# A two-layer streaming encoder step: order of one weight load and place of another

## Chip, cores and metric

The kernel runs on one core of a Trainium2 chip. The metric is the time of one execution in microseconds (us), as the median of several runs. The core has a matrix engine (TensorE, PE in the views; PEld is its weight load), VectorE (DVE), ScalarE (ACT), GpSimd (POOL) and SyncE (SP), which here only issues transfers (DMAs) and waits.

## What is computed

The reference runs one inference step of a two-layer encoder for a prompt of 2048 tokens and a sample of 64 tokens, with shared weights. Layer 0 joins latent attention and an mLSTM. Layer 1, which the change touches, is a gated DeltaNet:

```python
def gdn_mixer(h, conv_past, S0, w_in, w_conv, a_log, dt_bias, g_out, w_out):
    qkv, a, bb, z = split_cols(h @ w_in, IN_C_SIZES)          # 3072, 8, 8, 1024 columns
    xp = jnp.concatenate([conv_past.astype(dt), qkv], axis=1)
    conv = w_conv[0] * xp[:, 0:t]
    for j in range(1, CONV_W):
        conv = conv + w_conv[j] * xp[:, j:j + t]
    q, k, v = split_cols(jax.nn.silu(conv), (G_HEADS * G_DK, G_HEADS * G_DK, G_HEADS * G_DV))
    ...
    S1, os_ = lax.scan(gdn_chunk, S0.astype(jnp.float32), xs)
    o = from_chunks(os_).transpose(0, 2, 1, 3)
    o = rmsnorm(o, g_out).astype(dt).reshape(bsz, t, MIX_C) * jax.nn.silu(z)
    return (o @ w_out, xp[:, t:], S1.astype(dt))
```

After it come `x = x + gate * y` and a last RMSNorm with the weights `g_final`.

## The kernel before

All data is 32-bit floats. The program is a row of phases, each with its own buffers and a barrier behind it (`run`, L2829). Layer 1 has three of them.

`project_c` (from L1552, about 2271 to 3350 us) is the second input projection. Its weights `w_in` (1024 x 4112, 16.8 MB) stay on chip and come in seven column parts: six of 512 columns for q, k and v, and a last one of 1040 columns for a, b and the gate z. SP issues them in that order; before part j it waits until part j - 2 has landed (L1680 to L1683). Behind them, in the same instruction stream of SP, stand all stores of the phase: q and k blocks (`scratch_g_qT`, `scratch_g_kT`, L1696), token-major tiles (L1702) and gated z (L1688). The tiles of x come through GpSimd's queue, one at a time (`load_x`, L1713).

The order of work is one list, `work`, that every engine walks through (built from L1619 to L1655). An item is "norm" or "x" (normalise, transpose and scale one tile of x), "block" (one block of 128 columns of q, k or v for all tokens of a round: 8 products, then convolution and SiLU on the other engines), "turn" (transposing a block's result), "z" (512 columns of the gate for one tile) or "ab" (the 16 columns of a and b for one tile). Round 0 is the sample (one tile), rounds 1 to 4 are four prompt tiles each. Blocks 0 to 3 of round 0 run first, between the x tiles of round 1; then round 1 goes through its 24 blocks, with block b + 4 of round 0 behind block b. The list `rest` holds the z and ab items of the round (in round 1 those of round 0 too: three, then eight z and four ab). One of them is popped at each odd block (L1649), and what is left at the end of round 1 follows there. TensorE waits for a weight part in round 0 items only (L1747); for z and ab items of round 0 it is the last part.

ScalarE turns a z item with tanh (`d_tz`), VectorE finishes it (`d_zo`, L1892, L1895); all of them share three PSUM banks in turn with the blocks. VectorE also makes `d_sl`, the SiLU result (L1888), in two buffers: for the third it waits until the store of the first has landed.

`local` (from L2015, 3351 to 3547 us) is the state-free phase: for each of 17 tiles of 128 tokens the decays, the key and query scores, and the inverse of the diagonal 32 x 32 triangles by a solver on VectorE (`Solver`, L1904), four tiles per batch. SP's order for a tile t: load the solver's input of tile t - 1 (`l_B`, L1936), store the tile's scores (L2093 to L2099), load keys and queries of tile t + 3 (L2086, L2087). The first step of a batch on VectorE waits for the four `l_B` of that batch (L1985 on).

`recur` (from L2263, 3547 to the end) is the sequential part: for each tile the products with the state, the state's update, the norm, the gate and the output projection with `w_out` (L2533), which lags one tile. SP's loads at its start, in order: blocks, turned keys and queries, keys and values (`r_kv`) of tile 0, the solver's input, z of tile 0, the same of tile 1, then `w_out` (4.19 MB), two rows `gate` (each spread to 128 partitions), x of tile 0, z and x of tile 1, `g_fin` and the sample's state. GpSimd's order per tile: scale keys and values of the next tile (L2675, L2676), scale its z (L2678), then the power for the norm of the current tile (`r_ms`, L2701). VectorE's order: the norm's mix (L2773, L2776), then the copy of a 32 x 32 join into `r_TT` (L2732), for which TensorE waits before it goes on (L2512).

Of the kernel before, what the change touches and what calls it, by code (L numbers as in the profile page):

```python
# [25 lines left out]
P = 128  # L26
D = 1024
# [3 lines left out]
KD = D // P  # L31
NT = SEQ // P
NP = PAST // P
TS = NT
# [5 lines left out]
GH, GD, GC = 8, 128, 3072  # L40
# [1511 lines left out]
def project_c(nc, io, sc, K):  # L1552
# [4 lines left out]
    with ExitStack() as ctx:  # L1557
# [76 lines left out]
        for r in range(1, len(ROUNDS)):  # L1634
            for q in (0, 1) if r == 1 else (r,):
                rest += [Item("z", q, j, half) for j in range(len(ROUNDS[q])) for half in range(2)] + \
                        [Item("ab", q, j) for j in range(len(ROUNDS[q]))]
            for b in range(NB):
                put_block(r, b)
                if r == 1 and b + 4 < NB:  # L1640
                    put_block(0, b + 4)

                starts, ends = (range(19, 23), range(20, 24)) if r == 1 else (range(3, 19, 5), range(5, 21, 5))
                if r + 1 < len(ROUNDS) and b in ends:
                    work.append(Item("x", r + 1, ends.index(b)))
                if r + 1 < len(ROUNDS) and b in starts:
                    work.append(Item("norm", r + 1, starts.index(b)))
                if b % 2 == 1:
                    work.append(rest.pop(0))  # L1649
                if r == 1 and b == 22:  # L1650
                    work.append(Item("tails", 0))
            if r == 1 or r == len(ROUNDS) - 1:
                work += rest
                rest = []
# [22 lines left out]
        @block.sync  # L1677
        def _(sp):
            sp.dma_start(prow[:, :], io["state_gdn_conv"].rearrange("j (b p) -> (j b) p", p=P)).then_inc(past_in, 16)
            for j, (c0, c1) in enumerate(parts):  # L1680
                if j >= 2:
                    sp.wait_ge(w_sem[j - 2], 16)
                sp.dma_start(w_in[:, :, c0:c1], io["c_w_in"][:, c0:c1].rearrange("(k p) n -> p k n", p=P)).then_inc(w_sem[j], 16)  # L1683
            for w in work:
                if w.kind == "z":
# [329 lines left out]
def local(nc, io, sc, K):  # L2015


    with ExitStack() as ctx:
# [3 lines left out]
        def sem(name):  # L2022
            return nc.alloc_semaphore("l_" + name)
# [13 lines left out]
        bank = [ctx.enter_context(nc.psum_tensor(f"l_bank{i}", [P, 512], F32)) for i in range(8)]  # L2037
        filled = [sem(f"filled{b}") for b in range(8)]
        freed = [sem(f"freed{b}") for b in range(8)]
        par_d, par_a, own, decayed, masked, squared = (sem(n) for n in ("par_d", "par_a", "own", "decayed", "masked", "squared"))  # L2040
        kT_in, qT_in = ([sem(f"{n}_in{v}") for v in range(LOADS)] for n in ("kT", "qT"))
        st_aT, st_D, st_nA = ([sem(f"{n}{u}") for u in range(2)] for n in ("st_aT", "st_D", "st_nA"))
        const = {name: K["consts"][:, j, :] for j, name in enumerate(CONST_NAMES)}
# [36 lines left out]
        def _(sp):  # L2080
            def load(t):
                v = t % LOADS
                if t >= LOADS:
                    done(sp, "qk1", t - LOADS)
                    sp.wait_ge(squared, t - LOADS + 1)
                sp.dma_start(kT[v][:, :, :], sc["g_kT"][t]).then_inc(kT_in[v], 16)  # L2086
                sp.dma_start(qT[v][:, :, :], sc["g_qT"][t]).then_inc(qT_in[v], 16)  # L2087
# [15 lines left out]
            for t in range(TILES):  # L2103
                if t >= 1 and (t - 1) // 4 < SOLVED:
                    sp.wait_ge(st_D[(t - 1) % 2], 64 * ((t - 1) // 2 + 1))
                    solver.load(sp, sc["g_D"], (t - 1) // 4, (t - 1) % 4)
                store(t)
                if t + LOADS < TILES:
                    load(t + LOADS)
                if t >= 8 and t % 4 == 0 and t // 4 - 2 < SOLVED:  # L2110
                    solver.store(sp, sc["g_T"], sc["g_TTd"], t // 4 - 2)
            for u in range(2):
# [2 lines left out]
                sp.wait_ge(st_D[u], 64 * n)  # L2115
                sp.wait_ge(st_nA[u], 32 * n)
            solver.stored(sp, SOLVED - 1)

        @block.tensor
        def _(pe):  # L2120
# [142 lines left out]
def recur(nc, io, sc, K):  # L2263


    with ExitStack() as ctx:
        def sb(name, shape):
            return ctx.enter_context(nc.sbuf_tensor("r_" + name, shape, F32))

        def sem(name):  # L2270
            return nc.alloc_semaphore("r_" + name)

        GR = range(2)
        TILES = NT + 1
        w_out = sb("w_out", [P, KD, D])
        gate = sb("gate", [P, 2, D])
        g_fin = sb("g_fin", [P, D])
        kT, qT, TT, aT, z = ([sb(f"{n}{u}", [P, GH, P]) for u in range(2)] for n in ("kT", "qT", "TT", "aT", "z"))

        kv = [sb(f"kv{u}", [P, 2, GH, P]) for u in range(2)]  # L2280
        ke, vb = [m[:, 0] for m in kv], [m[:, 1] for m in kv]
        x = [sb(f"x{u}", [P, D]) for u in range(2)]
        S = [sb(f"S{s}", [P, GH, P]) for s in range(2)]
        Sd, R, U, o_sb, mix = (sb(n, [P, GH, P]) for n in ("Sd", "R", "U", "o", "mix"))
        mixT = sb("mixT", [P, KD, P])
        nA = [sb(f"nA{u}", [P, GH, P]) for u in range(2)]
# [11 lines left out]
        freed = [sem(f"freed{b}") for b in range(8)]  # L2298
        kT_in, qT_in, lv_in, aT_in, kv_in, z_in, x_in = (
            [sem(f"{n}_in{u}") for u in range(2)] for n in ("kT", "qT", "lv", "aT", "kv", "z", "x"))  # L2300
        (w_in, state_in, cleared, state_set, wk_ready, ke_ready, vb_ready, gz_ready, sd_ready, r_ready, squared, o_mean, o_rstd,
         scaled, mix_ready, y_gated, x2_ready, x2_squared, x2_mean, x2_rstd, y_ready, y_stored, states_stored) = (
            sem(n) for n in ("w_in", "state_in", "cleared", "state_set", "wk_ready", "ke_ready", "vb_ready", "gz_ready", "sd_ready",
                             "r_ready", "squared", "o_mean", "o_rstd", "scaled", "mix_ready", "y_gated", "x2_ready",
                             "x2_squared", "x2_mean", "x2_rstd", "y_ready", "y_stored", "states_stored"))
        ident = K["consts"][:, 0, :]
# [49 lines left out]
            return a.unsqueeze(2).broadcast_to([P, a.shape[1], m])  # L2356

        def state_is(eng, t, c):
            if t == TS:
                eng.wait_ge(state_in, 16)  # L2360
            elif t == 0:
                eng.wait_ge(state_set, 1)
            else:
                used(eng, f"dS{c}", t - 1)

        def which(t):
# [5 lines left out]
        def _(sp):  # L2372
# [53 lines left out]
            load_blocks(1)  # L2426
            load_turned(1)
            load_kv(1)
            sp.dma_start(w_out[:, :, :], io["c_w_out"].rearrange("(k p) n -> p k n", p=P)).then_inc(w_in, 16)
            for s in range(2):  # L2430
                sp.dma_start(gate[:, s, :], sc["gate"][s, 1, :].partition_broadcast(P)).then_inc(w_in, 16)
            load_x(0)
            load_z(1)
            load_x(1)
            sp.dma_start(g_fin[:, :], io["g_final"].partition_broadcast(P)).then_inc(w_in, 16)
            sp.dma_start(S[SAMPLE][:, :, :], io["state_gdn_S"].rearrange("h k v -> k h v")).then_inc(state_in, 16)
            for t in range(TILES):
                if t + 2 < TILES:
                    sp.wait_ge(r_ready, 2 * (t + 1))
# [24 lines left out]
        def _(pe):  # L2464
# [77 lines left out]
            for t in range(TILES):  # L2542
# [18 lines left out]
                pe.wait_ge(aT_in[u], 2 * got)  # L2561
                for c in GR:
                    products("AU", t, c, lambda h: aT[u][:, h, :], lambda h: U[:, h, :])
                if t == 1:
                    pe.wait_ge(w_in, 64)

                more = t + 1 < TILES
                if more:
# [139 lines left out]
        def _(dve):  # L2708
# [28 lines left out]
            for t in range(TILES):  # L2737
# [23 lines left out]
                for c in GR:  # L2761
                    o, free = take(dve, f"AU{c}", t)
                    used(dve, f"QS{c}", t)
                    nc.vector.tensor_tensor(o_sb[:, heads(c), :], o_sb[:, heads(c), :], view(o), ALU.add).then_inc(free, 1)
                if t == 1:
                    dve.wait_ge(w_in, 64)
                dve.wait_ge(squared, t + 1)
                nc.vector.scalar_tensor_tensor(ms[:, GH:2 * GH], ms[:, 0:GH], 1.0 / GD, K["eq"][:, t, :],
                                               ALU.mult, ALU.add).then_inc(o_mean, 1)
# [33 lines left out]
def build(nc, io):  # L2803
# [5 lines left out]
    with ExitStack() as ctx:  # L2809
# [15 lines left out]
        def keep(stack, shapes):  # L2825
            for name, shape in shapes.items():
                K[name] = stack.enter_context(nc.sbuf_tensor("k_" + name, shape, F32))
# [15 lines left out]
                K[n] = K[n][:, :]  # L2843
            run(setup, project_a, project_past, attend, mlstm)
        run(project_c)
        keep(ctx, {"gg": [P, T1, GH], "sx": [P, T1, 3, GH], "nk": [P, T1, GH], "bk": [P, T1, GH], "eq": [P, T1, GH]})
        run(local, recur)


# [35 lines left out]
```

## Time and profile before

| | |
|---|---|
| median of 3 runs | 4111.11 us (4103.36 to 4114.28) |
| profiled execution, its own time | 4113.93 us |
| its span, first to last instruction | 4112.3 us |
| TensorE busy | 3808.7 us, 93% of the span |
| VectorE, ScalarE, GpSimd busy | 40%, 27%, 9% |
| mean granted clock of TensorE | 0.943 of full |
| transfers | 362 MB, mean 88 GB/s |

One execution is shown by the hardware profiler. In a timeline row stand the start in us from the span's start, the duration in us, the engine, the line of the kernel, the operation with output and input, and how many were merged; in brackets the idle time of the engine ahead of it and what ended that. A line such as "L1763" belongs to the kernel printed above. The granted clock is 1.00 at 2.4 GHz and 0.50 at 1.2 GHz.

### The profile page before, as it was taken

The page shows a single profiled execution, that of the slowest core. Times are in us where ns is not written, and L with a number is a line of the kernel's source. Part 1 is how long each engine was busy: PE and PEld are TensorE (multiplying, and loading weights), DVE is VectorE, ACT ScalarE, POOL GpSimd, SP SyncE. Part 2 cuts the span into 40 slices and gives each one's busy share as a digit, 9 for nine tenths or more (in the row PEclk, how much of TensorE's full clock was granted, in tenths as well). Part 3 has the DMA queues.
Part 4 walks back from the last instruction along what each step waited for, and adds up shares of the span by engine and source line. Part 5 has one row for each costly group of instructions (what it writes and reads, how often), then busy time and mean ns, then how long its engine had stood idle before and what let it go on. Part 6 is the DMA issues. An engine that isn't in the chain of part 4 may idle for free. (4 is left out here: it accounts for less than half of the span.)

```text
span 4112.3 us, 46037 instructions
## 1 busy us (share of the span) xinstructions
PE 3808.7 (93%) x17396; PEld 2194.4 (53%) x17396; DVE 1655.3 (40%) x2919; ACT 1090.8 (27%) x2792; POOL 379.6 (9%) x558
## 2 busy tenths in 40 slices
PE   6999999999689999998998599999999988599998
PEld 2555555554345555555554355545444468566665
DVE  0222222222225555544444244334434338466654
ACT  1111122211024444432221222223231235222222
POOL 0000000000000000000000110000000001234332
PEclk9999999999858999997999699999999988699999
DMA  7211111111562000004321511111111137755552
GB/s 278 82 42 54 51 54 50 53 45 31 198 165 59 24 23 19 14 7 150 103 88 53 201 37 50 53 54 57 54 54 39 54 101 203 223 158 155 160 149 79
DMA packets 316465, 362.11 MB, mean 88 GB/s; under 512 B 111067, under 2 KB 236454, under 8 KB 314094
## 3 DMA queue, kind: packets, MB, share of 16 engines
q1 hardware_dynamic: 277770, 307.26, 24.6%
q0 software_dynamic: 7536, 26.09, 2.1%
q10 hardware_dynamic: 30964, 26.13, 2.1%
q8 instruction: 125, 2.05, 0.2%
q14 instruction: 70, 0.57, 0.0%
HBM read 231.42 MB, written 127.99 MB: 87 GB/s over the span
## 5 line engine op out<-in xcount | busy, mean ns | idle before, releaser
L396 PE MATMUL a_bank<-a_w_in,a_hT 128*128 128x512 f32 (+5 forms) x2176 | 780.4, 515 | 5.6 <-ACT a_qT L535 3.4
L1763 PE MATMUL d_bank<-d_hT,d_w_in 128*128 128x512 f32 (+1 forms) x1920 | 729.4, 537 | 5.9 <-ACT d_hT L1807 5.9
L396 PEld LDWEIGHTS a_bank<-a_w_in,a_hT 128*128 128x128 f32 (+1 forms) x2176 | 383.9, 188 | 375.1 <-issue 320.2
L1763 PEld LDWEIGHTS d_bank<-d_hT,d_w_in 128*128 128x128 f32 x1920 | 341.4, 196 | 358.0 <-issue 358.0
L890 PE MATMUL c_ps<-c_kT,c_q 96*128 96x512 f32 (+5 forms) x688 | 308.1, 583 | 16.8 <-DMA c_kT<-scratch_kT 9.7
L1769 PE MATMUL d_bank<-d_w_in,d_hT 128*128 128x512 f32 (+3 forms) x816 | 273.5, 485 | 0.0
L2533 PE MATMUL r_bank<-r_w_out,r_mixT 128*128 128x512 f32 (+1 forms) x544 | 247.5, 604 | 2.1 <-ACT r_mixT L2592 2.1
L1876 DVE SCALAR_TENSOR_TENSOR d_cv<-d_xb,k_wconv,d_cv 128x512 f32<-128x512 f32 (+1 forms) x360 | 237.0, 658 | 12.8
L1293 PE MATMUL m_bank<-m_w_out,m_mixT 128*128 128x512 f32 (+1 forms) x544 | 238.4, 596 | 0.7 <-ACT m_mixT L1381 0.7
L1874 DVE TENSOR_SCALAR d_cv<-d_xb,k_wconv 128x512 f32<-128x512 f32 (+1 forms) x120 | 53.0, 441 | 415.7 <-ACT d_xb L1818 404.8
L1021 DVE TENSOR_REDUCE c_part<-c_ps 128x1 f32<-128x1024 f32 (+9 forms) x144 | 137.7, 960 | 185.6 <-PE c_ps L890 183.2
L989 ACT ACTIVATE c_prob<-c_ps,c_negmax 128x1024 f32<-128x1024 f32 (+8 forms) x208 | 176.7, 851 | 131.7 <-DVE c_negmax L1025 86.1
L903 PE MATMUL c_pst<-k_consts,c_prob 128*128 128x128 f32 (+1 forms) x1160 | 200.7, 290 | 9.1 <-DVE c_probT L966 6.0
L925 PE MATMUL c_pso<-c_probT,c_v 128*64 128x128 f32 (+1 forms) x2320 | 206.5, 294 | 0.2 <-DVE c_probT L966 0.2
L890 PEld LDWEIGHTS c_ps<-c_kT,c_q 96*128 96x128 f32 (+1 forms) x688 | 125.9, 200 | 150.6 <-issue 134.2
L1769 PEld LDWEIGHTS d_bank<-d_w_in,d_hT 128*128 128x128 f32 (+1 forms) x816 | 134.2, 194 | 120.4 <-issue 120.1
L973 ACT ACTIVATE c_probT<-c_pst 128x512 f32<-128x512 f32 (+3 forms) x172 | 94.0, 547 | 323.6 <-PE c_pst L903 323.4
L903 PEld LDWEIGHTS c_pst<-k_consts,c_prob 128*128 128x128 f32 (+1 forms) x1160 | 135.4, 147 | 83.2 <-issue 53.2
L1293 PEld LDWEIGHTS m_bank<-m_w_out,m_mixT 128*128 128x128 f32 (+1 forms) x544 | 101.1, 188 | 125.8 <-issue 125.7
L2533 PEld LDWEIGHTS r_bank<-r_w_out,r_mixT 128*128 128x128 f32 (+1 forms) x544 | 98.2, 187 | 115.0 <-issue 110.5
L1818 ACT ACTIVATE d_xb<-d_bank 128x512 f32<-128x512 f32 (+1 forms) x120 | 62.6, 521 | 364.5 <-PE d_bank L1763 357.4
L1822 ACT ACTIVATE d_th<-d_cv 128x512 f32<-128x512 f32 (+1 forms) x120 | 66.6, 555 | 347.8 <-DVE d_cv L1876 347.8
(362 smaller groups left out, 4371.2 us busy)
## 6 DMA issues: line engine op xcount, KB each, us to landing
r_kv<-scratch_qkv SPq DMA_DIRECT2D x17, 1024.0 KB, 5.9
scratch_qkv<-d_ts SPq DMA_DIRECT2D x64, 256.0 KB, 2.3
p_wada<-in_a_w_ada SPq DMA_DIRECT2D x3, 4096.0 KB, 25.4
b_wada<-in_c_w_ada ACTq DMA_DIRECT2D x3, 4096.0 KB, 24.0
d_w_in<-in_c_w_in SPq DMA_DIRECT2D x6, 2048.0 KB, 12.9
l_kT<-scratch_g_kT SPq DMA_DIRECT2D x17, 512.0 KB, 5.6
l_qT<-scratch_g_qT SPq DMA_DIRECT2D x17, 512.0 KB, 6.2
r_kT<-scratch_g_kT SPq DMA_DIRECT2D x17, 512.0 KB, 8.1
```

The costliest lines, as they stand in the source:

```text
L396: mm = nc.tensor.matmul(o[:n, 0:w], hT[u][:, k, :n], w_in[:, k, c0:c0 + w], start=(k == 0), stop=(k == KD - 1))
L890: mm = nc.tensor.matmul(ps[:n, o:o + b - a], q[k % 2][:, h, :n], kT[:, h, col0[t] + a:col0[t] + b], start=True, stop=True)
L903: mm = nc.tensor.transpose(pst[c % 2][:w, j % 4, :n], prob[s % 2][:n, j * P:j * P + w], ident[:n, :n])
L925: mm = nc.tensor.matmul(pso[k % 2][u * DV:(u + 1) * DV, h0 // 2, :n], v[:w, col0[t] // P + j, (h0 + u) * DV:(h0 + u + 1) * DV], probT[(2 * ...
L973: return nc.scalar.activation(out, src, ACT.Copy)
L989: nc.scalar.activation(prob[s % 2][:n, c0:c1], ps[:n, o:o + c1 - c0], ACT.Exp, bias=negmax[:n, s % 2:s % 2 + 1], accum_out=sums[at(t) % 2] ...
L1021: nc.vector.tensor_reduce(part[:n, s % 2, i:i + 1], ps[:n, o:o + c1 - c0], AXX, ALU.max).then_inc(part_max, 1)
L1293: mm = nc.tensor.matmul(o[:n, :], mixT[:, k, :n], w_out[:, k, half * 512:(half + 1) * 512], start=(k == 0), stop=(k == KD - 1))
L1763: mm = nc.tensor.matmul(o[:, 0:w.w], w_in[:, k, w.a * P:(w.a + 1) * P], hT[w.r % 2][:, k, 0:w.w], start=(k == 0), stop=(k == KD - 1))
L1769: mm = nc.tensor.matmul(o[:n, 0:width], hT[w.r % 2][:, k, w.a * P:w.a * P + n], w_in[:, k, c0:c0 + width], start=(k == 0), stop=(k == KD - 1))
L1876: ins = nc.vector.scalar_tensor_tensor(cv[:, 0:w.w], xb[u][:, j:j + w.w], tap[j], cv[:, 0:w.w], ALU.mult, ALU.add)
L2533: mm = nc.tensor.matmul(o[:n, :], mixT[:, k, :n], w_out[:, k, half * 512:(half + 1) * 512], start=(k == 0), stop=(k == KD - 1))
```

## The change

It has two parts. In `project_c` the last column part of `w_in` (a, b and z) is loaded fourth instead of seventh, and in round 1 the z and ab items are popped at odd blocks from the ninth on only (b > 8); the rest follows at the end of the round as before. In `local` SP gets twelve loads more, one in each tile from 3 to 14, directly behind the tile's loads of keys and queries: `c_w_out` in eight pieces of 128 rows, the two gate rows, `g_final`, and the sample's state. They go to buffers that live through both phases, and SP waits for all of them at the end of `local`. In `recur` the corresponding loads and the waits on them are taken out.

```diff
-                if b % 2 == 1:
+                if b % 2 == 1 and (r > 1 or b > 8):
                     work.append(rest.pop(0))
...
-            for j, (c0, c1) in enumerate(parts):
-                if j >= 2:
-                    sp.wait_ge(w_sem[j - 2], 16)
+            last = len(parts) - 1
+            loads = [0, 1, 2, last] + list(range(3, last))
+            for k, j in enumerate(loads):
+                c0, c1 = parts[j]
+                if k >= 2:
+                    sp.wait_ge(w_sem[loads[k - 2]], 16)
                 sp.dma_start(w_in[:, :, c0:c1], io["c_w_in"][:, c0:c1].rearrange("(k p) n -> p k n", p=P)).then_inc(w_sem[j], 16)
...
                 if t + LOADS < TILES:
                     load(t + LOADS)
+
+                if 3 <= t < 3 + KD:
+                    k = t - 3
+                    sp.dma_start(K["w_next"][:, k, :], io["c_w_out"][k * P:(k + 1) * P, :]).then_inc(next_in, 16)
+                if t in (11, 12):
+                    sp.dma_start(K["gate_next"][:, t - 11, :], sc["gate"][t - 11, 1, :].partition_broadcast(P)).then_inc(next_in, 16)
+                if t == 13:
+                    sp.dma_start(K["g_fin"][:, :], io["g_final"].partition_broadcast(P)).then_inc(next_in, 16)
+                if t == 14:
+                    sp.dma_start(K["S_sample"][:, :, :], io["state_gdn_S"].rearrange("h k v -> k h v")).then_inc(next_in, 16)
                 if t >= 8 and t % 4 == 0 and t // 4 - 2 < SOLVED:
                     solver.store(sp, sc["g_T"], sc["g_TTd"], t // 4 - 2)
...
             solver.stored(sp, SOLVED - 1)
+            sp.wait_ge(next_in, 16 * (KD + 4))
...
-        w_out = sb("w_out", [P, KD, D])
-        gate = sb("gate", [P, 2, D])
-        g_fin = sb("g_fin", [P, D])
+        w_out, gate, g_fin = K["w_next"], K["gate_next"], K["g_fin"]
...
-        S = [sb(f"S{s}", [P, GH, P]) for s in range(2)]
+        S = [sb("S0", [P, GH, P]), K["S_sample"]]
...
         def state_is(eng, t, c):
-            if t == TS:
-                eng.wait_ge(state_in, 16)
-            elif t == 0:
+            if t == 0:
                 eng.wait_ge(state_set, 1)
-            else:
+            elif t != TS:
                 used(eng, f"dS{c}", t - 1)
...
             load_kv(1)
-            sp.dma_start(w_out[:, :, :], io["c_w_out"].rearrange("(k p) n -> p k n", p=P)).then_inc(w_in, 16)
-            for s in range(2):
-                sp.dma_start(gate[:, s, :], sc["gate"][s, 1, :].partition_broadcast(P)).then_inc(w_in, 16)
             load_x(0)
             load_z(1)
             load_x(1)
-            sp.dma_start(g_fin[:, :], io["g_final"].partition_broadcast(P)).then_inc(w_in, 16)
-            sp.dma_start(S[SAMPLE][:, :, :], io["state_gdn_S"].rearrange("h k v -> k h v")).then_inc(state_in, 16)
...
-                if t == 1:
-                    pe.wait_ge(w_in, 64)
...
-                if t == 1:
-                    dve.wait_ge(w_in, 64)
...
-        keep(ctx, {"gg": [P, T1, GH], "sx": [P, T1, 3, GH], "nk": [P, T1, GH], "bk": [P, T1, GH], "eq": [P, T1, GH]})
+        keep(ctx, {"gg": [P, T1, GH], "sx": [P, T1, 3, GH], "nk": [P, T1, GH], "bk": [P, T1, GH], "eq": [P, T1, GH],
+                   "w_next": [P, KD, D], "gate_next": [P, 2, D], "g_fin": [P, D], "S_sample": [P, GH, P]})
```

## Rows read from the trace of the kernel before

**Rows 1.** Page, part 2: granted clock and transfer engines, 40 slices of the span.

```profile
PEclk9999999999858999997999699999999988699999
DMA  7211111111562000004321511111111137755552
```

**Rows 2.** Waits of TensorE, 2240 to 2400: us in total, times, longest.

```profile
PE d_pst L1756 <- DVE d_xn L1865: 30.9, 5, 10.2
PE d_psc L1742 <- DMA d_prow<-in_state_gdn_conv: 21.5, 1, 21.5
PE d_bank L1763 <- ACT d_hT L1807: 5.9, 2, 3.6
```

**Rows 3.** Loads of the tile d_w_in on SP's queue.

```profile
L1683 SPq DMA_DIRECT2D d_w_in<-in_c_w_in x7: 368/368/574, 2271.5 to 2307.4; - x7
DMA to landing us min/median/max: 10.0/13.2/17.2
```

**Rows 4.** Timeline, TensorE and VectorE, start of the second projection.

```profile
2352.02 7.08 PE L1769 MATMUL d_bank<-d_w_in,d_hT 128*64 128x512 f32 x16
2324.89 0.23 DVE L1888 SCALAR_TENSOR_TENSOR d_sl<-d_th,d_cv 128x64 f32<-128x64 f32 x1 [11.19 <-DMA scratch_g_qT<-d_sl]
```

**Rows 5.** Timeline of TensorE: end of the first prompt round, and one later item.

```profile
2620.62 10.98 PE L1769 MATMUL d_bank<-d_w_in,d_hT 128*128 128x16 f32 x64
2631.44 9.98 PE L1763 MATMUL d_bank<-d_hT,d_w_in 128*128 128x512 f32 x16
2642.13 7.03 PE L1763 MATMUL d_bank<-d_hT,d_w_in 128*128 128x512 f32 x16
2820.37 1.86 PE L1769 MATMUL d_bank<-d_w_in,d_hT 128*128 128x16 f32 x16
```

**Rows 6.** Busy by window, end of the first round: length, engines, granted clock, DMA.

```profile
2625.00:2630.00 5.00, 5.00 (x25) 5.00 (x25) 0.39 (x4) 2.60 (x8) 0.00 (x0) 0.50 0.17 52
```

**Rows 7.** The gate's last step on VectorE: duration min/median/max in ns.

```profile
L1895 DVE TENSOR_TENSOR d_zo<-d_bank,d_tz x34: 682/692/692, 2360.2 to 3279.2; 128x512 f32<-128x512 f32 x32, 64x512 f32<-64x512 f32 x2
```

**Rows 8.** Timeline of SP, GpSimd, VectorE and TensorE, start of the recurrence.

```profile
3571.91 0.44 SPq L2429 DMA_DIRECT2D r_w_out<-in_c_w_out  x1
3578.60 1.59 SPq L2402 DMA_DIRECT2D r_z<-scratch_z  x1
3579.41 1.89 POOL L2675 TENSOR_TENSOR r_kv<-r_kv,r_wk 128x1024 f32<-128x1024 f32 x1 [4.99 <-DMA r_kv<-scratch_qkv]
3581.26 1.89 POOL L2676 TENSOR_TENSOR r_kv<-r_kv,k_nk 128x1024 f32<-128x1024 f32 x1
3595.62 2.34 POOL L2678 TENSOR_TENSOR r_z<-r_z,k_g_gout 128x1024 f32<-128x1024 f32 x1 [12.47 <-DMA r_z<-scratch_z]
3597.92 1.65 POOL L2701 TENSOR_TENSOR r_ms<-r_ms,k_expo 128x8 f32<-128x8 f32 x1
3599.60 2.05 DVE L2773 TENSOR_TENSOR r_mix<-r_o,r_ms 128x1024 f32<-128x1024 f32 x1 [15.71 <-POOL r_ms L2701]
3604.54 1.94 PE L2512 MATMUL r_bank<-r_TT,r_X 64*64 64x64 f32 x16 [18.37 <-DVE r_TT L2732]
```

**Rows 9.** Loads of the tile r_z, 3540 to 3600 (two, the second slower).

```profile
DMA to landing us min/median/max: 12.0/14.5/17.0
```

**Rows 10.** Busy time by window, start of the recurrence.

```profile
3584.00:3590.00 6.00, 1.94 (x16) 1.78 (x16) 0.00 (x0) 0.69 (x2) 0.00 (x0) 0.50 1.03 410
```

**Rows 11.** Timeline of SP and VectorE, state-free phase.

```profile
3403.24 0.43 SPq L1936 DMA_DIRECT2D l_B<-scratch_g_D  x1
3408.92 0.17 DVE L1996 TENSOR_TENSOR l_prod<-l_T,l_B 128x4 f32<-128x4 f32 x1 [1.22 <-DMA l_B<-scratch_g_D]
3442.82 0.43 SPq L1936 DMA_DIRECT2D l_B<-scratch_g_D  x1
3449.65 0.15 DVE L1996 TENSOR_TENSOR l_prod<-l_T,l_B 128x4 f32<-128x4 f32 x1
```

**Rows 12.** Landing of the l_B load issued at 3442.82.

```profile
DMA to landing us min/median/max: 6.3/6.3/6.3
```

More of the change, by code:

```diff
@@ L2039, in local @@
         freed = [sem(f"freed{b}") for b in range(8)]
-        par_d, par_a, own, decayed, masked, squared = (sem(n) for n in ("par_d", "par_a", "own", "decayed", "masked", "squared"))
+        par_d, par_a, own, decayed, masked, squared, next_in = (
+            sem(n) for n in ("par_d", "par_a", "own", "decayed", "masked", "squared", "next_in"))
         kT_in, qT_in = ([sem(f"{n}_in{v}") for v in range(LOADS)] for n in ("kT", "qT"))
@@ L2300, in recur @@
             [sem(f"{n}_in{u}") for u in range(2)] for n in ("kT", "qT", "lv", "aT", "kv", "z", "x"))
-        (w_in, state_in, cleared, state_set, wk_ready, ke_ready, vb_ready, gz_ready, sd_ready, r_ready, squared, o_mean, o_rstd,
+        (cleared, state_set, wk_ready, ke_ready, vb_ready, gz_ready, sd_ready, r_ready, squared, o_mean, o_rstd,
          scaled, mix_ready, y_gated, x2_ready, x2_squared, x2_mean, x2_rstd, y_ready, y_stored, states_stored) = (
-            sem(n) for n in ("w_in", "state_in", "cleared", "state_set", "wk_ready", "ke_ready", "vb_ready", "gz_ready", "sd_ready",
+            sem(n) for n in ("cleared", "state_set", "wk_ready", "ke_ready", "vb_ready", "gz_ready", "sd_ready",
                              "r_ready", "squared", "o_mean", "o_rstd", "scaled", "mix_ready", "y_gated", "x2_ready",
```

## The prediction, made before the changed kernel was seen

> **What bounds the kernel now.** I began with the page: TensorE is busy for 93% of the span (table above), and its granted clock falls below full only in a few slices, which are the places where it stands still or has thin work; the DMA line says how full the transfer engines are there [rows 1]. So time can only come from these places. The change touches three of them: the start of the second projection (about 2271 to 2332 us), the end of its first prompt round (about 2620 to 2642), and the state-free phase with the start of the recurrence (3351 to 3605). For each I read who waited for whom on TensorE, then the timeline there.
>
> **Part 1, the order of the weight loads.** Its aim can only be a wait of TensorE for `w_in`. The waits of TensorE from 2240 to 2400 have three entries: on VectorE's `d_xn`, on the conv state, on ScalarE's `d_hT`. None is on `d_w_in` [rows 2]. The seven loads are issued from 2271.5 to 2307.4, and the last and widest takes 17.2 us [rows 3], so all weights are there at 2307.4 + 17.2 = 2324.6. The first gate item (`z`) starts at 2352.02 with no idle time ahead of it, 27 us later [rows 4]. So having the gate's columns fourth, some 17 us earlier, removes a wait that costs nothing: **0 us**.
>
> What does stand still there is the row with VectorE's 11.19 us: it waits for a store of `g_qT`, which SP can only issue once its last weight load is out (after 2307.4), and which then lands behind the weights in the same queue, at 2324.9 [rows 4]. That holds up the fifth x tile and with it the first wide block. In the new order the same bytes go through the same queue. SP now waits for the narrow load ahead of the last one and issues its last load about 6 us later, the stores behind it too, but they still land when the queue has emptied, at about the same 2324.9. Again 0 us, with bounds of -5 (the stall gone: TensorE's longest wait there, 10.2 us, down to the mean of the four others, (30.9 - 10.2) / 4 = 5.2 [rows 2]) and +2 (the queue empties a little later). I take 0, since the bytes decide.
>
> **Part 1, the gate items.** `z` and `ab` items leave blocks 1, 3, 5 and 7 of the first round, four in all; so seven instead of three remain for its end: three `z` and four `ab`. TensorE's work is the same. Three `z` in a row are no jam: each takes TensorE some 7 us, and ScalarE and VectorE together need less than 2 (the last step takes 0.69 [rows 7]). What I looked at longer is the run of `ab` items. In the kernel before, four of them already stand in a row here (one popped at block 23, three left over). These 16-column products take 10.98 us instead of 4 x 1.86 = 7.44, and the wide block after them 9.98 instead of 7.03, [rows 5], because the granted clock is at its low level, 0.50 or 1.2 GHz, in between [rows 6]. That is 3.5 + 3.0 = 6.5 us lost. In the changed kernel the same four items stand in the same place, but 21 us of dense `z` products go ahead of them, where before it was an idle gap and transposes. The clock may fall later in the run, or not at all. Bounds: +1 to -6.5. The nearest row is the same run itself, so most of the loss stays: **-1 us**.
>
> **Part 2, what leaves the recurrence.** 4.19 MB of `w_out`, two gate rows (2 x 0.52), `g_fin` and the sample state (0.52 each) leave SP's queue. The largest idle time of TensorE here is 18.37 us, ended by VectorE's copy into `r_TT` at 3604.5 [rows 8]. Followed back: that copy stands in VectorE's order behind the mix of tile 0 (3599.60), which waited 15.71 us for GpSimd's power `r_ms` (3597.92). GpSimd in turn had finished `kv` of tile 1 at 3581.26 + 1.89 = 3583.15 and then stood 12.47 us on `z` of tile 1, until 3595.62. That `z` was issued at 3578.60, behind `w_out` (3571.91), both gate rows and `x` of tile 0, and landed 17.0 us later [rows 8, 9]. Without the moved loads only `x` of tile 0 and `z` itself (1.05 MB) remain behind `kv`, which was there at 3579.41. At the 410 GB/s of this stretch [rows 10] that is 2.6 us, so `z` lands at about 3582.0, before GpSimd is ready for it. GpSimd then starts at 3583.15 instead of 3595.62: **-12.5 us**. Late next is the rest of the same chain: `z` and the power (about 4 us), mix and copy (4.9 us), so TensorE goes on at about 3592 and 18.4 - 12.5 = 5.9 us of its gap remain. The blocks of tile 2, next in SP's order, are issued earlier by as much or more. Bounds: -10 (`z` lands 3.6 us later than worked out) and -14 (the clock, low at 3584 to 3590, is back a little sooner). The waits on `w_in` and `state_in` that disappear do not show as waits: 0.
>
> **Part 2, what comes into the state-free phase.** Twelve transfers of 0.52 MB, one in each tile from 3 to 14, directly after that tile's loads in SP's order. Each costs SP about 0.45 us of issue (the rows of `l_B`) and the engines 0.52 MB / 410 GB/s = 1.28 us, together 1.73. Directly behind each stands the next load of `l_B`, the solver's input, and VectorE waits for three of those. The one for tile 3, issued at 3403.24, is already late: VectorE stood 1.22 us for it at 3408.92 [rows 11], so all 1.73 come on top. The one for tile 7 is issued at 3442.82 and lands 6.3 us later, at 3449.1; VectorE takes it at 3449.65 without idle [rows 11, 12], so 0.55 of the 1.73 is hidden and 1.2 shows. For the third, in tile 12, I take 0.1 by the same pattern. VectorE sets the pace from tile 4 on, so this is not made good: 1.7 + 1.2 + 0.1 = **+3 us**. The others are hidden by loads that run three tiles ahead; if that cover were gone, each would cost its 1.73, 20.8 in all. Bounds: +0.5 and +20.8; I take +3 because TensorE's and VectorE's rows show no other wait on a load.
>
> The Trainium skill (DMA: Bandwidth & Descriptors, Anatomy of one DMA and Bandwidth) speaks against cutting one 4 MB load into eight: a fixed 2.0 us for each transfer beside bytes / 436 GB/s, and a rule to make transfers 1 MiB or larger. By it, as an estimate, twelve of 0.52 MB take 38 us one after the other, and with all of that exposed the kernel would end at about 4137. The trace does not bear that out for queued transfers: `w_out`, both gate rows, `x` and `z` landed within 3595.6 - 3579.4 = 16.2 us [rows 8], where the formula gives 24.
>
> **The sum.** 0 - 1 - 12.5 + 3 = -10.5 us. The profiled execution took 4113.93 us, of which the span is 4112.3; it lies 2.8 above the median 4111.11. 4113.9 - 10.5 = 4103.4, and set on the median **4100.6**.
>
> **Rivals.**
> A, the clock stays high. The dense `z` items keep the clock up over the four `ab` items: -6.5 instead of -1, sum -16, 4095.1. For it: every single `ab` between dense blocks runs at 1.86 [rows 5]. Against it: four in a row are over 7 us of thin work with nothing dense between.
> B, the state-free phase pays half. The engines are at 0.7 in the slices of this phase [rows 1], and a transfer that lands while the stores of a tile are in the queue delays more than the one load behind it. At half of the 20.8 the sum is -12.5 + 10.4 = -2, 4109. Against it: the loads of keys and queries run three tiles ahead.
> C, slower. Each of the twelve transfers lies on the path with its full 1.73 us, since SP's order puts it ahead of the next tile's stores and solver load, and VectorE sets the pace: -12.5 + 20.8 = +8.3, 4119.4. It decides from 12.5 / 12 = 1.04 us per transfer. Against it: only one `l_B` is late today.
> D, the first part doesn't do what it says: that is my own forecast for the load order, since no wait on those weights is there to be removed. Were there one after all, the most it could return is the 5 us above: 4095.6.
>
> **How the numbers follow.** The forecast gets 0.55, A and D together 0.2, B 0.17, C 0.08. The forecast's own bounds, -12.5 - 1 + 0.5 = -13 and -10 + 1 + 4 = -5, are 4098 to 4106. The range takes in A and D below (-12.5 - 6.5 + 0.5 = -18.5, 4092.6) and most of B above, and the three runs shown lie 11 us apart, so a median is not sharper than 2 or 3 us: 4090 to 4109. About 0.3%, 12.3 us, is what a measurement of this kernel can tell from no change. Faster than that: a quarter of the forecast's cases and most of A and D, 0.14 + 0.17 = 0.31. Slower than that: half of C and a little of B, 0.05. Between them: 0.64.
>
> **What would show it.** TensorE's waits at the start of the second projection unchanged, with no `d_w_in`, and VectorE's wait for the `g_qT` store still about 11 us: part 1 is nothing. The run of `ab` items near 2640 at 7.4 or 11 us: A or not. GpSimd's `z` of tile 1 without a wait and TensorE's gap of 18.4 us down to about 6: the main term. VectorE's waits on `l_B` at tiles 4, 8 and 12, 3, 1.2 and 0.1 us: the price. The prediction is wrong if new waits on `l_kT` or `l_qT` appear in the state-free phase, if the gap at the start of the recurrence ends no sooner, or if another wait follows it there.

## The result, and the profile after

The changed kernel takes **4099.48 us** (median of 9 runs, 4095.54 to 4105.36) against 4111.11 for the kernel before (also 9 runs). The ratio is 0.997, with a 95% interval of 0.9961 to 0.9978. That is 11.6 us less between the medians, where the prediction was 10.5 less and 4100.6. The change is small, about 0.3%, but the interval leaves no change out. The profiled execution took 4099.79 us, its span 4098.2, at a mean granted clock of 0.946 (before: 4113.93, 4112.3, 0.943).

Where do the 14.1 us between the two spans lie? The table cuts each profiled execution at five instructions that every kernel here has: SP's load of `d_prow` (the second projection begins), TensorE's first wide block, SP's first load of `l_kT` (the state-free phase begins), SP's first load of `r_nA` (the recurrence begins), and TensorE's first product with the weights `w_out` (`r_w_out` before, `w_next` with the change). All are durations in us from one cut to the next.

| kernel | up to the projection | to the first wide block | rest of the projection | state-free phase | start of the recurrence | rest of the recurrence |
|---|---|---|---|---|---|---|
| before | 2271.1 | 61.3 | 1019.3 | 195.9 | 71.5 | 493.2 |
| after | 2269.7 | 60.9 | 1019.4 | 196.6 | 60.0 | 491.5 |
| after - before | -1.4 | -0.4 | +0.1 | +0.7 | **-11.5** | -1.7 |

One column moved: the start of the recurrence, -11.5 us. The phases ahead of the projection are the same code, and over the ten kernels of this document they end between 2265.9 and 2275.9, so the -1.4 in the first column is how executions differ by themselves; the last column is no firmer, as the experiments will show.

**The start of the projection.** First the page's two lines for the 40 slices (granted clock, transfer engines), to be held against [rows 1].

```profile
PEclk9999999999858999997999699999999998799999
DMA  7211111110562100004221511111111128755652
```

Then the waits of TensorE from 2230 to 2400 (total us, times, longest), for [rows 2].

```profile
PE d_pst L1759 <- DVE d_xn L1868: 31.2, 5, 10.0
PE d_psc L1745 <- DMA d_prow<-in_state_gdn_conv: 22.2, 1, 22.2
PE d_bank L1766 <- ACT d_hT L1810: 5.9, 2, 3.6
```

The loads of `d_w_in` in the same stretch, for [rows 3], and VectorE's row and the first z item in the timeline, for [rows 4].

```profile
L1686 SPq DMA_DIRECT2D d_w_in<-in_c_w_in x7: 368/368/575, 2270.1 to 2311.2; - x7
DMA to landing us min/median/max: 9.6/13.3/18.5
```

```profile
2323.17 0.22 DVE L1891 SCALAR_TENSOR_TENSOR d_sl<-d_th,d_cv 128x64 f32<-128x64 f32 x1 [11.00 <-DMA scratch_g_qT<-d_sl]
2419.81 7.08 PE L1772 MATMUL d_bank<-d_w_in,d_hT 128*64 128x512 f32 x16
```

The waits are the same three as before, to a few tenths. Counted from the cut at the start of the phase, the last load is issued at 41.5 us instead of 36.3 (2311.2 - 2269.7 and 2307.4 - 2271.1), and the store of `g_qT` still lands when the queue has emptied: VectorE stands 11.00 us for it instead of 11.19. The first z item now starts at 2419.81, not 2352.02, and nothing changes by that.

**The run of `ab` items.** TensorE's timeline at the end of the first prompt round, for [rows 5]. The first row merges four z and four `ab` items. Below it, the busy time by window, for [rows 6] (length; PE, PEld, DVE, ACT, POOL with counts; granted clock; share and GB/s of the transfer engines).

```profile
2592.76 37.45 PE L1772 MATMUL d_bank<-d_w_in,d_hT 128*128 128x512 f32 x128
2630.05 9.32 PE L1766 MATMUL d_bank<-d_hT,d_w_in 128*128 128x512 f32 x16
2640.09 7.03 PE L1766 MATMUL d_bank<-d_hT,d_w_in 128*128 128x512 f32 x16
```

```profile
2625.00:2630.00 5.00, 5.00 (x25) 5.00 (x25) 0.17 (x1) 0.00 (x0) 0.00 (x0) 0.50 0.00 0
```

The dense z products ahead did not hold the clock up. It is at 0.50 again, the wide block after the run takes 9.32 us (9.98 before), and of the 37.45 us the four z items have 27.63 (the same four alone, in e5 below), so the four `ab` took 9.8 (10.98 before), where single ones take 4 x 1.86 = 7.44 [rows 5].

**The start of the recurrence.** SP, GpSimd and TensorE in the timeline, for [rows 8], and the window after the first two scalings, for [rows 10].

```profile
3571.85 0.45 SPq L2413 DMA_DIRECT2D r_z<-scratch_z  x1
3579.99 1.90 POOL L2679 TENSOR_TENSOR r_kv<-r_kv,r_wk 128x1024 f32<-128x1024 f32 x1 [6.43 <-DMA r_kv<-scratch_qkv]
3581.84 1.90 POOL L2680 TENSOR_TENSOR r_kv<-r_kv,k_nk 128x1024 f32<-128x1024 f32 x1
3583.70 2.35 POOL L2682 TENSOR_TENSOR r_z<-r_z,k_g_gout 128x1024 f32<-128x1024 f32 x1
3586.01 1.64 POOL L2705 TENSOR_TENSOR r_ms<-r_ms,k_expo 128x8 f32<-128x8 f32 x1
3592.63 1.94 PE L2518 MATMUL r_bank<-r_TT,r_X 64*64 64x64 f32 x16 [6.78 <-DVE r_TT L2736]
```

```profile
3579.40:3584.00 4.60, 2.26 (x75) 2.09 (x72) 0.76 (x2) 3.58 (x19) 4.01 (x3) 0.94 1.02 415
```

GpSimd goes from `kv` to z with no wait; the 12.47 us are gone. TensorE's gap is 6.78 us instead of 18.37, ended by the same copy into `r_TT`.

**The state-free phase.** VectorE's three first steps of a batch at tiles 4, 8 and 12, for [rows 11].

```profile
3408.29 0.17 DVE L1999 TENSOR_TENSOR l_prod<-l_T,l_B 128x4 f32<-128x4 f32 x1 [2.74 <-DMA l_B<-scratch_g_D]
3449.52 0.17 DVE L1999 TENSOR_TENSOR l_prod<-l_T,l_B 128x4 f32<-128x4 f32 x1
3492.13 0.17 DVE L1999 TENSOR_TENSOR l_prod<-l_T,l_B 128x4 f32<-128x4 f32 x1 [0.37 <-DMA l_B<-scratch_g_D]
```

They wait 2.74, 0 and 0.37 us, 3.1 together, where the kernel before waits 1.22 once. No wait on another load shows in this phase, before or after; none on `l_kT` or `l_qT`.

### The profile page after: what moved, and what is told of

It is laid out like the page before. It is cut to its first block and busy times, and to the rows that moved or that the text cites. A ratio compares the mean times of both kernels' runs of the same rounds, so it can differ in the third digit from the quotient of the medians.

```text
span 4098.2 us, 46040 instructions
## 1 busy us (share of the span) xinstructions
PE 3804.2 (93%) x17396; PEld 2189.7 (53%) x17396; DVE 1656.7 (40%) x2919; ACT 1091.9 (27%) x2792; POOL 374.0 (9%) x558
## 5 line engine op out<-in xcount | busy, mean ns | idle before, releaser
L890 PE MATMUL c_ps<-c_kT,c_q 96*128 96x512 f32 (+5 forms) x688 | 306.8, 581 | 17.6 <-DMA c_kT<-scratch_kT 10.4
L2539 PE MATMUL r_bank<-k_w_next,r_mixT 128*128 128x512 f32 (+1 forms) x544 | 248.8, 607 | 2.1 <-ACT r_mixT L2596 2.1
L2539 PEld LDWEIGHTS r_bank<-k_w_next,r_mixT 128*128 128x128 f32 (+1 forms) x544 | 98.4, 188 | 116.0 <-issue 111.5
```

The costliest lines, as they stand in the source:

```text
L890: mm = nc.tensor.matmul(ps[:n, o:o + b - a], q[k % 2][:, h, :n], kT[:, h, col0[t] + a:col0[t] + b], start=True, stop=True)
L2539: mm = nc.tensor.matmul(o[:n, :], mixT[:, k, :n], w_out[:, k, half * 512:(half + 1) * 512], start=(k == 0), stop=(k == KD - 1))
```

## The experiments

The theory is the prediction's: the load order is worth nothing, the transfers taken out of the recurrence bring some 12 us, and put into the state-free phase they cost some 3. Against it stand B and C (the phase pays half or all of the twelve), D (the first part does something after all), and, for the 6.5 us at the `ab` items, the question of what would bring them back. Kernels e1 to e4 were compared with one median of the kernel before, 4111.96, and e5 to e8 with another, 4113.22.

**e1, part 1 alone.** The first two hunks of the change (`loads` in place of `enumerate(parts)`, and `b > 8`), nothing else.

> Only the first part: the gate's columns loaded fourth, gate items from the ninth block on. Theory (no wait on these weights, the clock still falls over the four ab items): within 1.5 us of the kernel before, no wait on d_w_in in TensorE's rows, VectorE's wait for the g_qT store still about 11 us. Rival (part 1 carries a share of the 11.6 us gained): 3 us or more below the kernel before.

Measured: 4112.05 us (median of 12), ratio 0.9999 [0.9991, 1.0008]. Below, first TensorE's wait at the start of the projection, then its wait at the start of the recurrence.

```profile
PE d_pst L1759 <- DVE d_xn L1868: 30.9, 5, 9.5
```

```profile
PE r_bank L2515 <- DVE r_TT L2735: 20.3, 1, 20.3
```

Part 1 does nothing that can be measured. The wait at the start is 30.9 us as before, and VectorE still stands 10.5 us for the store of `g_qT`.

**e2, part 2 alone.** All other hunks.

> Only the second part: weights of the recurrence loaded in the state-free phase. Theory: all of the gain, 10 to 12 us below the kernel before, TensorE's gap at the start of the recurrence near 6.8 us instead of 18.4, VectorE's waits on l_B near 3 us instead of 1.2. Rival (part 1 carries a share): 8 us or less.

Measured: 4102.88 us (11 runs), ratio 0.9975 [0.9965, 0.9985], which overlaps that of the whole change. The rows: TensorE's wait at the start of the recurrence, and VectorE's for `l_B`.

```profile
PE r_bank L2515 <- DVE r_TT L2733: 5.8, 1, 5.8
DVE l_prod L1996 <- DMA l_B<-scratch_g_D: 4.9, 2, 3.3
```

The gain is part 2's: the gap is 5.8 us. The wait on `l_B` is 4.9, more than the 3 expected.

**e3, no load moved to another phase.** The kernel before, where x of tile 0 and z and x of tile 1 are issued ahead of `w_out`. If z waits only because of the order in the queue, GpSimd's wait goes by this too.

```diff
             load_kv(1)
+            load_x(0)
+            load_z(1)
+            load_x(1)
             sp.dma_start(w_out[:, :, :], ...
...
-            load_x(0)
-            load_z(1)
-            load_x(1)
```

> The kernel before, with x of tile 0, z and x of tile 1 issued ahead of w_out and the gate rows at the start of the recurrence; nothing is loaded in the state-free phase. Theory (GpSimd stood on z because it was queued behind w_out): GpSimd's wait on z of tile 1 gone, -11 to -12.5 us there; if the blocks of tile 2, still behind the 6.3 MB, now come late, some of it is given back, down to -6. Rival (the gap comes from the amount of data, not from what z stands behind): within 2 us of the kernel before.

Measured: 4103.79 us (11 runs), ratio 0.9984 [0.9974, 0.9993]. GpSimd and TensorE in the timeline:

```profile
3580.78 2.34 POOL L2678 TENSOR_TENSOR r_z<-r_z,k_g_gout 128x1024 f32<-128x1024 f32 x1
3599.26 1.90 POOL L2675 TENSOR_TENSOR r_kv<-r_kv,r_wk 128x1024 f32<-128x1024 f32 x1 [11.54 <-DMA r_kv<-scratch_qkv]
```

```profile
3589.70 1.94 PE L2512 MATMUL r_bank<-r_TT,r_X 64*64 64x64 f32 x16 [8.39 <-DVE r_TT L2732]
3607.51 1.70 PE L2478 MATMUL r_bank<-r_Tc,r_nA 32*32 32x32 f32 x32 [3.46 <-issue]
3609.14 9.39 PE L2533 MATMUL r_bank<-r_w_out,r_mixT 128*128 128x512 f32 x16
```

The order in the queue was the cause: z comes without a wait and the gap falls to 8.39 us. But now what stands behind `w_out` is late: GpSimd waits 11.54 us for keys and values of tile 2, TensorE 3.46 us before the join of that tile (the last of its blocks landed at 3607.42), and the first product with `w_out` takes 9.39 us, where every other kernel here has 7.13. The start of the recurrence takes 64.5 us, against 71.5 before and 60.0 after.

**e4, the twelve transfers alone.** The kernel before, with the change's twelve loads in the state-free phase going to buffers that nobody reads; the recurrence loads its own as before. This prices what is added, without what is saved.

```diff
+        w_next, gate_next, g_fin, S_sample = sb("w_next", [P, KD, D]), sb("gate_next", [P, 2, D]), sb("g_fin", [P, D]), sb("S_sample", [P, GH, P])
+        next_in = sem("next_in")
...
                 if t + LOADS < TILES:
                     load(t + LOADS)
+                if 3 <= t < 3 + KD:
+                    k = t - 3
+                    sp.dma_start(w_next[:, k, :], io["c_w_out"][k * P:(k + 1) * P, :]).then_inc(next_in, 16)
...
+            sp.wait_ge(next_in, 16 * (KD + 4))
```

> The kernel before, with the twelve loads added to the state-free phase into buffers of its own that nobody reads; the recurrence keeps its loads. It measures the price of the loads alone. Theory: +1 to +3 us, and VectorE's waits on l_B grow from 1.2 to about 3 us, no other new wait. Rival (each transfer costs its full 1.73 us): +15 us or more.

Measured: 4113.21 us (11 runs), ratio 0.9999 [0.999, 1.0009]. VectorE's waits on `l_B`:

```profile
DVE l_prod L1996 <- DMA l_B<-scratch_g_D: 2.8, 1, 2.8
```

The interval leaves at most +0.09%, 3.7 us, for all twelve; rival B's 10.4 and C's 20.8 are excluded. In the profile the phase takes 198.0 us.

**e5, the `ab` items ahead of the z items.** The kernel before; in the list `rest` the two halves change places. The run of thin items at the end of round 1 disappears, since they are now popped one by one between blocks.

```diff
-                rest += [Item("z", q, j, half) for j in range(len(ROUNDS[q])) for half in range(2)] + \
-                        [Item("ab", q, j) for j in range(len(ROUNDS[q]))]
+                rest += [Item("ab", q, j) for j in range(len(ROUNDS[q]))] + \
+                        [Item("z", q, j, half) for j in range(len(ROUNDS[q])) for half in range(2)]
```

> The kernel before, with the ab items at the head of each round's list of gate items, so that none is left for the end of the first round: no run of four there, three z items in its place. Theory (the clock falls over four thin items in a row, and the next wide block pays too): -4 to -6.5 us, granted clock full through the end of the first round, each ab item about 1.9 us, the first wide block of the second round 7.03 us. Rival (the clock falls because of the transposes and the idle gap ahead, not because of the ab items): within 2 us of the kernel before.

Measured: 4104.61 us (11 runs), ratio 0.9977 [0.9968, 0.9986], some 9.5 us less. TensorE at the end of round 1, with the window by engine, then the end of the phase.

```profile
2594.43 27.63 PE L1769 MATMUL d_bank<-d_w_in,d_hT 128*128 128x512 f32 x64
2621.89 7.03 PE L1763 MATMUL d_bank<-d_hT,d_w_in 128*128 128x512 f32 x16
```

```profile
2620.00:2640.00 20.00, 20.00 (x65) 10.21 (x64) 7.01 (x11) 3.40 (x6) 1.09 (x4) 1.00 0.16 52
```

```profile
3331.04 0.60 PE L1779 MATMUL d_tok<-k_consts,d_sl 128*128 128x128 f32 x4
```

The clock is 1.00 throughout, and the block after the end items takes 7.03 us: the 6.5 us of [rows 5, 6] came back. In the table below the rest of the projection is shorter by 8.4, 1.9 more than that. One place where more is saved is the end of the phase. In the kernel before TensorE waits 2.93 us for VectorE's `d_sl` behind the last `ab` item of the phase; here the last item is a z, long enough to cover it:

```profile
3346.54 0.66 PE L1779 MATMUL d_tok<-k_consts,d_sl 128*128 128x128 f32 x4 [2.93 <-DVE d_sl L1888]
```

(This row is of the kernel before, the one of e5 stands above and has no wait.)

**e6, four stores on another queue.** The kernel before; the stores of `g_qT` of the first four sample blocks are issued by ScalarE, so they do not stand behind the weights in SP's queue.

```diff
-                if w.a < 2 * GH:
+                if w.a < 2 * GH and w.k >= 4:
...
                     nc.scalar.activation(th[:, 0:w.w], cv[:, 0:w.w], ACT.Tanh).then_inc(tanhed, 1)
+                    if 1 <= w.k <= 4:
+                        y = turns[w.k - 1]
+                        dst = sc["g_qT"][TS:TS + 1, :, y.a, 0:y.n]
+                        act.dma_start(dst.rearrange("j c n -> c j n"),
+                                      sl[y.k % 2][:, 0:y.w].rearrange("c (j n) -> c j n", n=y.n)).then_inc(st_s[y.k % 2], 16)
```

> The kernel before, with the stores of the first four sample blocks issued by ScalarE's queue instead of SP's, so they don't stand behind the weight loads. Theory (what stood still at the start of the second projection is this store's place in the queue, not the order of the weights): VectorE's wait of 11.2 us down to 3 us or less, first wide block about 5 us earlier, -4 to -5 us in all. Rival (the x tile's own load is late anyway): VectorE waits less but TensorE starts the wide block no sooner, within 1.5 us.

Measured: 4107.91 us (11 runs), ratio 0.9989 [0.998, 0.9998], some 4.5 us less. VectorE and TensorE in the timeline:

```profile
2311.54 0.22 DVE L1893 SCALAR_TENSOR_TENSOR d_sl<-d_th,d_cv 128x64 f32<-128x64 f32 x1 [0.32 <-ACT d_th L1822]
```

```profile
2319.50 1.97 PE L1756 MATMUL d_pst<-k_consts,d_xn 128*128 128x128 f32 x8 [5.35 <-DVE d_xn L1870]
2325.31 15.12 PE L1763 MATMUL d_bank<-d_hT,d_w_in 128*128 128x512 f32 x40 [3.84 <-ACT d_hT L1807]
```

VectorE no longer waits for the store, TensorE's wait ahead of the fifth x tile falls from 10.2 to 5.35 us, and the first wide block comes 56.9 us into the phase instead of 61.3. So what stands still at the start of the projection is the store's place in SP's queue and not the order of the weights.

**e7, each moved load behind the next `l_B`.** The changed kernel; each of the twelve goes one tile later, right after the solver's load and ahead of the tile's stores.

```diff
                     solver.load(sp, sc["g_D"], (t - 1) // 4, (t - 1) % 4)
+                if 4 <= t < 4 + KD:
+                    k = t - 4
+                    sp.dma_start(K["w_next"][:, k, :], ...
...
                 store(t)
                 if t + LOADS < TILES:
                     load(t + LOADS)
-
-                if 3 <= t < 3 + KD:
-                    k = t - 3
-                    sp.dma_start(K["w_next"][:, k, :], ...
```

> The changed kernel, with each of the twelve loads moved behind the solver's load that follows it, into the next tile. Theory (the price of the loads is the delay of l_B): VectorE's waits on l_B back to about 1.2 us, 1 to 2 us below the changed kernel, 11 to 13.5 below the kernel before. Rival (the price comes from shared transfer engines): the same waits as in the changed kernel, no difference to it.

Measured: 4098.68 us (5 runs), ratio 0.9962 [0.9949, 0.9976]. VectorE's waits on `l_B`:

```profile
DVE l_prod L1999 <- DMA l_B<-scratch_g_D: 2.3, 1, 2.3
```

The wait is 2.3 us, and 1.9 in e8 with the same edit. The kernels without the twelve loads have 1.2 to 2.1 (before, e1, e3, e5, e6), those with the loads where the change puts them 2.8 to 4.9 (after, e2, e4). So by these two profiles the order gives back most of what the loads cost in these waits. In the whole time this is too small to be told from the changed kernel: the two intervals overlap, and the phase, 194.1 us instead of 196.6, moved by less than its scatter.

**e8, what paid, together.** Part 2 of the change with the edits of e5, e6 and e7, without part 1.

> The second part of the change alone, with the three edits above: ab items first, the first four stores on ScalarE's queue, the twelve loads behind the solver's loads. Theory (the four causes lie in different places and add up): -10.5 - 5 - 4.5 - 1.5 = about -21 us, 4090. Rival (what one place gives is taken back in the next): -15 us or less.

Measured: **4088.56 us** (5 runs), ratio 0.9946 [0.9932, 0.996]: faster than the kernel before, and with an interval that ends just below that of the changed one (0.9961 to 0.9978). That is 16 to 28 us less than the kernel before, so the rival (15 or less) is out; the 21 expected lie in this range, and so do the 24.3 that e2, e5 and e6 gave by themselves (10.3 + 9.5 + 4.5 by their ratios). TensorE's gap at the start of the recurrence and VectorE's wait on `l_B`:

```profile
PE r_bank L2519 <- DVE r_TT L2737: 6.3, 1, 6.3
DVE l_prod L2001 <- DMA l_B<-scratch_g_D: 1.9, 1, 1.9
```

In the profile not all of e5's gain is there. At three places the clock is low again for a short time. Two come right behind a single `ab` item (the wide blocks at 2413.65 and 2475.2), the third is a z item at 2570.80, with no `ab` near it, behind a wait of TensorE of 2.12 us and eight short products (e5 has the same wait there, and its z item takes 7.03 us). The first of them, an `ab` item and the wide and the narrow block behind it, with its window:

```profile
2411.94 1.86 PE L1769 MATMUL d_bank<-d_w_in,d_hT 128*128 128x16 f32 x16
2413.65 10.54 PE L1763 MATMUL d_bank<-d_hT,d_w_in 128*128 128x512 f32 x32
```

```profile
2415.00:2420.00 5.00, 5.00 (x10) 2.05 (x9) 1.69 (x7) 0.78 (x4) 0.55 (x2) 0.78 0.20 61
```

And the same place in e5:

```profile
2413.72 1.86 PE L1769 MATMUL d_bank<-d_w_in,d_hT 128*128 128x16 f32 x16
2415.42 8.84 PE L1763 MATMUL d_bank<-d_hT,d_w_in 128*128 128x512 f32 x32
```

The two blocks take 10.54 us instead of 8.84 with TensorE busy for the whole window, at a mean granted clock of 0.78. Three times 1.7 us is 5.1, and the first wide block, 8.57 us here and 9.47 in e5, gives 0.9 back: together the 4.2 by which the rest of the projection is longer here than in e5. Why the clock falls at these places and not in e5, whose list is the same, is open.

The stages of all eight, cut as in the table above:

| kernel | to the first wide block | rest of the projection | state-free phase | start of the recurrence | rest |
|---|---|---|---|---|---|
| e1 part 1 | 61.3 | 1018.5 | 194.8 | 71.2 | 491.5 |
| e2 part 2 | 61.0 | 1018.8 | 194.5 | 60.1 | 490.8 |
| e3 z ahead | 61.6 | 1018.6 | 190.9 | 64.5 | 493.1 |
| e4 loads twice | 60.8 | 1019.2 | 198.0 | 72.4 | 493.4 |
| e5 ab first | 60.4 | 1010.9 | 192.7 | 72.3 | 490.8 |
| e6 stores on ScalarE | 56.9 | 1018.6 | 194.1 | 71.6 | 493.3 |
| e7 l_B ahead | 61.6 | 1018.7 | 194.1 | 61.2 | 493.2 |
| e8 together | 56.3 | 1015.1 | 194.8 | 59.3 | 492.1 |

The edits of part 2, e3, e5 and e6 each show in their own column, well above the scatter of the others there. The last column goes from 490.8 to 493.4 whatever was changed, and the state-free phase without the twelve loads from 190.9 to 195.9: in these two one execution says little.

## Why the prediction held, and where its steps were off

**Load order, 0 (-5 to +2).** Shown: e1 is at 0.9999, no wait on `d_w_in` is there before or after, and the last load went out 5.2 us later in the phase (the step said about 6) with no effect. The lower bound had the right place and price, too: with the stall removed in another way, e6 brings 4.4 us in the stage and 4.5 (0.8 to 8.2) in the time. D is settled by this: the place was worth 4 to 5 us, but not to a change of the weights' order.

**The `ab` run, -1 (+1 to -6.5).** The clock fell as before, so rival A fell. From the start of the four items to the end of the wide block behind them it is 20.80 us before and 19.14 after. But that difference is not the change's. The kernels whose order of items is the one before take 19.1 us there too (e2, e3, e6) or 20.8 (e4), and those with part 1 take 19.1 (e1, e7). The same order comes in two lengths, so a gain of 1 us is neither shown nor excluded; the term is about 0. What the profiled execution gained here it lost again at a z item ahead of the run (at 2565.82, 8.73 us instead of 7.03): from the first wide block to the second wide block of round 2 it is 309.75 us before and 309.42 after, and 308.57 to 309.65 in the other kernels with the same order (e2, e3, e4, e6). The 6.5 us were real, as e5 shows, but dense work ahead does not bring them back. Breaking up the run does.

**The recurrence, -12.5 (-10 to -14).** The mechanism is shown three ways: by the rows after, by e2 and by e3, where z alone is moved. `z` landed 35.6 us into the phase, 1.2 later than worked out, and GpSimd was not ready for it before 37.0. The term is a little too large, and the number behind that is the moment at which GpSimd starts on z. The step took it from the end of `kv` of tile 1 before, 35.5 us into the phase. It is 35.5 to 37.5 in the four kernels with part 2 (after, e2, e7, e8) and 47.9 to 48.4 in the five with `w_out` loaded there first (before, e1, e4, e5, e6), 11.6 less in the mean. In the profile after, `kv` came 1.5 us later (33.3 us into the phase instead of 31.8, a wait of 6.43 instead of 4.99), but e4 has 33.1 without part 2 and e2 has 31.5 with it, so that is scatter and not the change. Over the same profiles the start of the recurrence takes 71.2 to 72.4 us with `w_out` first (mean 71.8) and 59.3 to 61.2 with part 2 (mean 60.15). That is **-11.7**.

**The state-free phase, +3 (+0.5 to +20.8).** The place was right, the waits on `l_B`; the size and its split were not. The waits at tiles 4, 8 and 12 were to be 3, 1.2 and 0.1 us, 3.1 more than the 1.22 before, and were 2.74, 0 and 0.37, 1.9 more. The step that failed is the second one: it let VectorE arrive as early as before, when it had been held up at tile 4 already. Counted from the start of the phase VectorE is ready at tile 8 1.3 us later than before, the load lands 2.0 us later, and the 0.55 us in hand cover the difference to within 0.15. Over all profiles these waits come to 1.6 us in the mean without the loads (before, e1, e3, e5, e6) and to 3.6 with them where the change puts them (after, e2, e4): **+2.0**. The length of the phase says +2.7 (193.7 and 196.4), with a scatter of several us among the five. The time of e4 bounds it better, to at most 3.7. So B and C fell: the twelve transfers, 15.4 us on the engines at the prediction's 1.28 each, are hidden but for the waits on `l_B`. The estimate by the Trainium skill (DMA: Bandwidth & Descriptors, Anatomy of one DMA and Bandwidth) was 38 us for the twelve, with all of it exposed; e4 leaves at most 3.7 exposed. The 2.0 us in it stand on that page for a transfer issued from GpSimd, and these are issued by SP, so what was tested is the exposure and not the page's figure.

**The sum.** The terms as the rows show them come to 0 + 0 - 11.7 + 2.0 = -9.7 (with the 2.7, -9.0), e2 without part 1 gives 4102.88 - 4111.96 = -9.1, and the median of the whole change moved by -11.6. The interval of the ratio (-9.0 to -16.0 us at 4111) takes them in, at its edge, and the prediction's -10.5 lies in it as well. That it came within 1.1 us of the median is luck: its errors (1 too much at the `ab` run, 0.8 too much saved, 1 too much paid) cancel in part, and the interval is 7 us wide.

## What to carry to other kernels

Before a load is put earlier, look for who waits on it. Here nobody waited for the gate's columns, so an early load was worth nothing, and everything came from a 0.5 MB load that stood behind 5.2 MB nobody needed yet. In one queue a small transfer landed only when the large one ahead of it had: z of tile 1 took 17.0 us from issue to landing behind `w_out` and the gate rows, and 10.2 ahead of them (e3). So put the large one into a phase whose queue has room, with a look at what someone waits for directly behind each piece, or give the small transfer another queue. Thin matrix products cost less here one by one between dense ones than in a row (e5), though e8 shows two single ones behind which the clock fell all the same.

## What the runs showed of the hardware that was not expected

- TensorE's granted clock goes to 0.50 while the engine is busy without a pause, in the row of 16-column products (5.00 of 5.00 us busy at 0.50, before and after), and 28 us of dense products ahead of the row don't change that. In e8 a single item between blocks was followed by the same fall (0.78 over 5 us, two blocks at 10.54 us), though in e5 the same two blocks took 8.84.
- A store of 32 KB landed only when what stood ahead of it in its queue had: issued by SP 36.7 us into the phase, it landed at 53.7, right behind the last weights at 53.5. Issued from ScalarE's queue at 32.9, it landed at 38.0 while the same weights were in flight, and VectorE's wait went from 11.2 to 0.3 us (e6).
- Taking out the transfers that stood behind them did not make the recurrence's first loads land sooner: GpSimd starts on `kv` of tile 1 31.2 to 33.1 us into the phase with `w_out` in the queue and 31.5 to 33.8 without.
